# Order of weight and input loads, and split of the norm, in the first stage of a hybrid decoder layer

**Trace summary.** How to read it: one execution, slowest core, us unless ns; L and a number is a source line. 1 busy time by engine, 2 the same in 40 slices (tenths; PEclk the granted TensorE clock), 3 DMA queues, 4 the chain that set the end, 5 groups by cost and what they waited for, 6 DMA issues and landing times.

```text
span 1034.2 us, 17590 instructions; the slowest of 8 cores (1028.1 to 1034.2 us)
## 1 busy us (share of the span) xinstructions
PE 918.8 (89%) x6070; PEld 469.6 (45%) x6070; DVE 567.4 (55%) x758; ACT 525.5 (51%) x849; POOL 296.8 (29%) x283
## 2 busy tenths in 40 slices
PE   1569999998989768965995999999999999999997
PEld 0224447776744343443443444444444444444443
DVE  6445541211128586866787577777777777122222
ACT  1134439999955564554797454545444544211111
POOL 5000002210004652472365244444444332100000
PEclk9969999999989898988998999999999999999999
DMA  9976009882005101043685255444322221242331
GB/s 185 184 173 133 1 10 141 114 126 41 3 21 128 26 2 26 16 63 80 210 236 188 41 82 82 71 67 77 61 37 35 42 42 46 78 139 90 116 123 61
DMA packets 36164, 87.85 MB, mean 85 GB/s; under 512 B 3696, under 2 KB 3984, under 8 KB 35824
## 3 DMA queue, kind: packets, MB, share of 16 engines
q0 software_dynamic: 21456, 41.59, 26.5%
q1 hardware_dynamic: 14624, 45.15, 13.4%
HBM read 111.12 MB, written 16.79 MB: 124 GB/s over the span
## 4 chain that ended last, share of the span: by engine, by line
PE 73%; DMA 7%; ACT 6%; DVE 6%; issue 5%; POOL 2%; DVEq 0%; ACTq 0%; POOLq 0%; SPq 0%
PE ps L1356 30%; PE ps L1432 15%; PE ps L440 6%; PE ps L849 6%; DMA sb_wa<-wada 4%; PE ps L347 3%; PE ps L355 3%; PE ps L457 3%; PE ps L861 3%; DMA sb_OT<-xT 2%; DVE sb_Ym L1141 1%; ACT sb_jkC L1270 1%; PE ps L1259 1%; ACT sb_jkC L1278 1%; DMA sb_FW<-wtv 1%
## 5 line engine op out<-in xcount | busy, mean ns | idle before, releaser
L1356 PE MATMUL ps<-sb_BIGA,sb_AR 128*128 128x512 bf16 x1408 | 305.7, 380 | 0.0
L1389 DVE SCALAR_TENSOR_TENSOR sb_AR<-ps,sb_smalls,sb_AR 128x1024 f32<-128x1024 f32 (+2 forms) x176 | 225.8, 1283 | 87.7 <-ACT sb_AR L1365 78.5
L1356 PEld LDWEIGHTS ps<-sb_BIGA,sb_AR 128*128 128x128 bf16 x1408 | 138.2, 98 | 167.2 <-issue 2.2
L1365 ACT ACTIVATE sb_AR<-ps,sb_smalls 128x1024 f32<-128x1024 f32 x88 | 106.0, 1204 | 158.8 <-PE ps L1356 158.8
L1432 PE MATMUL ps<-sb_wd,sb_G 128*128 128x512 bf16 x704 | 152.1, 379 | 0.0
L521 ACT ACTIVATE sb_ptf<-ps 128x512 bf16<-128x512 f32 (+1 forms) x288 | 135.6, 788 | 4.2 <-PE ps L440 2.9
L1343 POOL TENSOR_TENSOR sb_G<-sb_AR 128x2048 bf16<-128x2048 f32 x22 | 99.7, 4531 | 71.1 <-DVE sb_AR L1389 71.1
L1432 PEld LDWEIGHTS ps<-sb_wd,sb_G 128*128 128x128 bf16 x704 | 68.9, 98 | 83.1
L440 PE MATMUL ps<-sb_AR,sb_KZ 128*128 128x512 bf16 (+1 forms) x320 | 105.0, 348 | 1.2 <-ACT sb_VA L517 0.9
L457 PE MATMUL ps<-sb_VA,sb_ptf 128*128 128x65 bf16 x1088 | 80.0, 193 | 3.1 <-issue 2.6
L1468 DVE SCALAR_TENSOR_TENSOR sb_BIGA<-ps,sb_ssE,sb_BCE 128x1024 f32<-128x1024 f32 x16 | 20.5, 1284 | 109.8 <-ACT sb_ssE L1461 109.8
(11 more groups left out here) (176 smaller groups left out, 1108.7 us busy)
## 6 DMA issues: line engine op xcount, KB each, us to landing
sb_AR<-wup POOLq DMA_DIRECT2D x44, 256.0 KB, 3.8
sb_wa<-wada POOLq DMA_DIRECT2D x36, 256.0 KB, 5.0
sb_OT<-xT SPq DMA_DIRECT2D x4, 2048.0 KB, 18.5
sb_xtC<-x SPq DMA_DIRECT2D x16, 512.0 KB, 5.9
x1s<-sb_x1C SPq DMA_DIRECT2D x16, 512.0 KB, 6.8
sb_BIGA<-x1s SPq DMA_DIRECT2D x16, 512.0 KB, 4.3
out<-sb_BIGA SPq DMA_DIRECT2D x16, 512.0 KB, 2.9
sb_FW<-wfm POOLq DMA_DIRECT2D x24, 256.0 KB, 5.8
```

The source lines that it names most:

```text
L1356: ii = pe.matmul(PS[4 * (w % 2) + blk], W[w % 4][:, kc * 128:(kc + 1) * 128], hblk(kc, blk), start=(kc == 0), stop=(kc == 7))
L1365: act.activation(ACC[w % 3][:, hf * 1024:(hf + 1) * 1024], PSALL[:, o + hf * 1024: o + (hf + 1) * 1024], AF.Identity, bias=smalls[:, C_FCB ...
L1389: dve.scalar_tensor_tensor(ACC[w % 3][:, lo:hi], PSALL[:, o + lo - sh: o + hi - sh], smalls[:, C_FCW + ch * 3 + tap: C_FCW + ch * 3 + tap ...
```

**Timings so far.**

- time, median of 3 runs: 1034.22 us (1033.68 to 1035.98)
- profiled execution: 1035.78 us, span of the slowest core 1034.2 us
- spans of the 8 cores: 1028.1 to 1034.2 us
- TensorE matmul busy: 918.8 us (89%)
- VectorE busy: 567.4 us (55%)
- ScalarE busy: 525.5 us (51%)
- GpSimd busy: 296.8 us (29%)
- x block, SyncE's queue, x4, 2048 KB: median 18.5 us from issue to landing

**Reference program.**

```python
D_MODEL, BATCH, SEQ = 1024, 8, 2048        # FoX: 8 heads x 64, mLSTM: 4 heads x 128, D_FF = 2816

def rmsnorm(x, g):
    y = x * lax.rsqrt(jnp.mean(x * x, axis=-1, keepdims=True) + EPS)
    return y * g

def reference(x, c, w_ada, b_ada, g_pre_mix, ..., w_in, ...):
    mod = jax.nn.silu(c) @ w_ada[l] + b_ada[l]
    sh1, sc1, gt1, sh2, sc2, gt2 = [m[:, None, :] for m in jnp.split(mod, N_MOD, axis=-1)]
    h = rmsnorm(x, g_pre_mix[l]) * (1.0 + sc1) + sh1
    z = h @ w_in[l]
    fq, fk, fv, ff, mq, mk, mv, mi, mf, mo = jnp.split(z, cuts, axis=-1)
    # forgetting attention on fq, fk, fv with gates ff; chunkwise mLSTM on mq, mk, mv, mi, mf, mo
    mix = jnp.concatenate([fox_o, mlstm_o], axis=-1) @ w_out[l]
    x = x + gt1 * rmsnorm(mix, g_post_mix[l])
    # gated ConvFFN: second rmsnorm with sc2, sh2; w_up, causal conv, silu(ua) * ub, w_down
    x = x + gt2 * rmsnorm(y, g_post_ffn[l])
```

**Modification.** The load of the V and gate weights (`WTV`) no longer waits for x block 1 in GpSimd's queue; it follows the eight Q/K chunks at once. SyncE issues x block 2 only when `WTV` has landed. The squares of a block are made in two instructions of four chunks, and the sum on TensorE waits for each half. Scale and shift are done by ScalarE (`act_h`) for four chunks of block 0 and all eight of block 1. In block 0 the squares of block 1 come behind all copies of Q instead of between them, and the sum for block 1 comes behind the first V tile instead of ahead of it. `H_DVE` and `H_ACT` count the chunks that each engine has done by the end of each block.

```diff
--- before.py
+++ after.py
@@ -184,6 +184,8 @@
                 s_rstd = sem("act_rstdA")
                 s_xn = sem("dve_xnA")
                 s_h = sem("dve_hA")
+                s_ha = sem("act_hA")
+                H_DVE, H_ACT = [4, 4, 12, 20], [4, 12, 12, 12]
                 s_wtv = sem("dma_wtv")
                 s_w = [sem(f"dma_wq{i}") for i in range(8)]
                 s_zero = sem("dve_qz_zero")
@@ -252,7 +254,6 @@
                 ROWPS = PSALL[:, 2048:3072].bitcast(BF16)
 
                 with ExitStack() as phW:
-                    SQ = AP(BIGA, 16384, 3 * 512, [[2048, 8], [1, 512]])
                     RSTD = BCE
                     WTV = FW[:, 8192:12416]
                     W = [FW[:, i * 1024:(i + 1) * 1024] for i in range(8)]
@@ -275,11 +276,10 @@
                     pool.memset(onesH[:], 2.0 ** -7).then_inc(s_const, 1)
                     for n, ch in enumerate((4, 0, 5, 1, 6, 2, 7, 3)):
                         pool.dma_start(out=W[ch], in_=d_wfm[ch * 128:(ch + 1) * 128, :]).then_inc(s_w[ch], 16)
-                    pool.wait_ge(s_xb[1], 16)
                     pool.dma_start(out=WTV, in_=d_wtv).then_inc(s_wtv, 16)
                     pool.dma_start(out=cb[:], in_=d_consts).then_inc(s_cb, 16)
                     pool.wait_ge(s_modps, 16)
-                    pool.wait_ge(s_h, 8)
+                    pool.wait_ge(s_h, H_DVE[0])
                     pool.memset(AP(VA, NVA, 64, [[66, 128], [1, 1]]), 1.0).then_inc(s_ones, 1)
                     pool.wait_ge(s_va, 4)
                     for s in range(16, 20):
@@ -299,8 +299,11 @@
                     for blk in range(4):
                         if blk == 1:
                             sp.wait_ge(s_modps, 16)
+                        if blk == 2:
+                            sp.wait_ge(s_wtv, 16)
                         if blk >= 2:
-                            sp.wait_ge(s_h, 8 * (blk - 1))
+                            sp.wait_ge(s_h, H_DVE[blk - 2])
+                            sp.wait_ge(s_ha, H_ACT[blk - 2])
                         sp.dma_start(out=XB[blk % 2].rearrange("p (c t) -> p c t", c=8),
                                      in_=xblk(d_xT, blk)).then_inc(s_xb[blk % 2], 16)
                     sp.dma_start(out=cf[:], in_=d_consts).then_inc(s_cf, 16)
@@ -317,8 +320,9 @@
                     sp.wait_ge(s_bcw, 16)
 
                 def pe_ssum(blk):
-                    pe.wait_ge(s_sq, blk + 1)
                     for kc in range(8):
+                        if kc % 4 == 0:
+                            pe.wait_ge(s_sq, 2 * blk + 1 + kc // 4)
                         i = pe.matmul(PS[4 + blk % 2], onesD[:, :], hblk(kc, 3),
                                       start=(kc == 0), stop=(kc == 7))
                     i.then_inc(s_ssum, 1)
@@ -343,7 +347,12 @@
                             pe.wait_ge(s_w[ch], 16)
                         for kc in range(8):
                             if s == 0:
-                                pe.wait_ge(s_h, 8 * blk + kc + 1)
+                                if blk == 0:
+                                    pe.wait_ge(s_ha if kc % 2 else s_h, kc // 2 + 1)
+                                elif blk == 1:
+                                    pe.wait_ge(s_ha, 4 + kc + 1)
+                                else:
+                                    pe.wait_ge(s_h, H_DVE[blk - 1] + kc + 1)
                             i = pe.matmul(bank, W[ch][:, kc * 128:(kc + 1) * 128], hblk(kc, blk),
                                           start=(kc == 0), stop=(kc == 7))
                         i.then_inc(s_kps if s % 2 == 0 else s_qps, 1)
@@ -375,11 +384,11 @@
                             pe_ssum(0)
                     for blk in range(4):
                         if blk == 3:
-                            pe.wait_ge(s_h, 8 * (blk + 1))
+                            pe.wait_ge(s_h, H_DVE[blk])
                             pe_gates(3)
                         for s in range(12):
                             pe_proj(blk, s)
-                            if blk < 3 and s == (7 if blk == 0 else 2):
+                            if blk < 3 and s == (8 if blk == 0 else 2):
                                 pe_ssum(blk + 1)
                             if blk == 3 and s == 2:
                                 pe.wait_ge(s_cf, 16)
@@ -463,7 +472,22 @@
                     act.wait_ge(s_xb[blk % 2], 16 * (blk // 2 + 1))
                     if blk:
                         act.wait_ge(s_ssum, blk)
-                    act.activation(SQ, XB[blk % 2].rearrange("p (c l) -> p c l", l=512), AF.Square).then_inc(s_sq, 1)
+                    for hf in range(2):
+                        act.activation(AP(BIGA, 16384, 3 * 512 + hf * 8192, [[2048, 4], [1, 512]]),
+                                       XB[blk % 2][:, hf * 2048:(hf + 1) * 2048].rearrange("p (c l) -> p c l", l=512),
+                                       AF.Square).then_inc(s_sq, 1)
+
+                def act_h(blk, c):
+                    act.wait_ge(s_xn, blk * 8 + c + 1)
+                    act.activation(hblk(c, blk), XB[blk % 2][:, c * 512:(c + 1) * 512], AF.Identity,
+                                   bias=modT[:, c:c + 1], scale=der[:, c:c + 1]).then_inc(s_ha, 1)
+
+                def act_v(tt):
+                    act.wait_ge(s_vps, tt + 1)
+                    if tt == 0:
+                        act.wait_ge(s_ones, 1)
+                    act.activation(AP(VA, NVA, tt * 528, [[66, 8], [1, 64]]),
+                                   AP(PSALL, 4096, (tt % 4) * 512, [[64, 8], [1, 64]]), AF.Copy).then_inc(s_va, 1)
 
                 def act_rstd(blk):
                     act.wait_ge(s_ssum, blk + 1)
@@ -487,6 +511,10 @@
                     act.wait_ge(s_const, 5)
                     act_square(0)
                     act_rstd(0)
+                    act.wait_ge(s_der, 1)
+                    act.wait_ge(s_mod, 16)
+                    for c in (1, 3, 5, 7):
+                        act_h(0, c)
                     act.wait_ge(s_zero, 8)
                     for blk in range(4):
                         if blk in (1, 2):
@@ -500,8 +528,6 @@
                         if blk in (1, 2):
                             act_rstd(blk + 1)
                         act_q(blk, 1)
-                        if blk == 0:
-                            act_square(1)
                         act_q(blk, 2)
                         if blk == 3:
                             act.wait_ge(s_rowps, 1)
@@ -509,13 +535,19 @@
                             act.activation(ROWS[0:72, :], ROWPS[0:72, :], AF.Copy).then_inc(s_rows, 1)
                         act_q(blk, 3)
                         if blk == 0:
+                            act_square(1)
+                            act_v(0)
                             act_rstd(1)
-                        for tt in range(blk * 4, blk * 4 + 4):
-                            act.wait_ge(s_vps, tt + 1)
-                            if tt == 0:
-                                act.wait_ge(s_ones, 1)
-                            act.activation(AP(VA, NVA, tt * 528, [[66, 8], [1, 64]]),
-                                           AP(PSALL, 4096, (tt % 4) * 512, [[64, 8], [1, 64]]), AF.Copy).then_inc(s_va, 1)
+                            for c in range(4):
+                                act_h(1, c)
+                            act_v(1)
+                            for c in range(4, 8):
+                                act_h(1, c)
+                            act_v(2)
+                            act_v(3)
+                        else:
+                            for tt in range(blk * 4, blk * 4 + 4):
+                                act_v(tt)
                     for g in range(len(groups)):
                         act.wait_ge(s_s, g + 1)
                         act.activation(PT[g % NPT][:, 0:width(g)], scores(g)[:, 0:width(g)], AF.Exp).then_inc(s_exp, 1)
@@ -619,7 +651,7 @@
                             dve_xn(0, 2 * s - 21)
                     dve.wait_ge(s_der, 1)
                     dve.wait_ge(s_mod, 16)
-                    for c in range(8):
+                    for c in (0, 2, 4, 6):
                         dve_h(0, c)
                     for blk in range(4):
                         if blk == 3:
@@ -629,8 +661,8 @@
                         if blk == 0:
                             dve_kcopy(0, 2)
                             dve_kcopy(0, 3)
-                            for u in range(9):
-                                dve_norm(1, u)
+                            for c in range(8):
+                                dve_xn(1, c)
                         elif blk < 3:
                             dve_norm(blk + 1, 0)
                             dve_norm(blk + 1, 1)
```

**Outcome.** New time over old: 0.9971, so close to no change.

With the change the kernel takes 1030.63 us (median of 11 runs, 1029.05 to 1033.09), beside 1034.57 us for the kernel before on the same chips. The ratio, of means and not of medians, is 0.9971, with a 95% interval of 0.9958 to 0.9985: faster, by 3.0 us (1.6 to 4.3). The forecast was right in direction, and 1030.63 lies in its range, but it promised 7.2 us, more than twice what came.

What follows compares the result with a forecast made beforehand. TensorE was taken to wait for memory; x block 1 and V weights landing at 61 us, plus the chain, ended block 1's first Q/K group at 76.5, 7.5 us less. Forecast 1027.0 us, range 1023.5 to 1031.5.

Steps and rivals of the forecast that it cites:

- What bounds the stretch: Around block 0's end: TensorE idles 4.30 us for squares of x block 1, then until V weights, requested at 59.18, land at 71.56.
- That x block 1 and the V weights land by about 61 us: Loads before block 1: with V weights requested early and x block 2 held back, both land between 58 and 64 us.
- room of 8.9 us: DMA queues, 38 to 60 us: taking x block 2 out of the stretch frees about 8.9 us.
- The 12.4 us of the V weights: DMA queues: the V weights cost at most the 12.4 us they took nearly alone.
- The chain behind the landing: From 61 us: V tile 0 to 64.5, sum to 68, rstd to 69.7, multiplies to about 76, first Q/K group to 76.5.
- the sum, for one: Mean-square sum of block 1 on TensorE, behind V tile 0: 3.6 us at most, to 68 us.
- 7.5 predicted at that point: End of block 1's first Q/K group: about 76.5 us instead of 82.22 plus 1.8, 7.5 us less.
- The way to the other side that the prediction named: x block 1, sharing with V weights, lands late; gain lost and 2 us more, 1036 us; chance of slower 0.04.
- The low clock that was to go with it: TensorE, fed in small pieces, stays at 0.43 against 0.22 us a matmul through V and half of block 1.
- the split of the norm in its chain: Block 1's norm: eight multiplies at 0.65 us with scale and shift beside them on ScalarE, to about 76 us.

**Why the direction was right and the size was not.**

**The main cause.** The change made the kernel 3.0 us faster (ratio 0.9971), since block 1 of the Q/K products no longer waits for V products that wait for V weights. It did not make it 7 us faster, since the V weights, asked for early, take their turns with x block 1 in the DMA engines and delay it by 7.0 us: its squares started 26.2 us after its issue instead of 19.2 (mean of 8 cores), and the norm of block 1, which hangs on it, became the path. With only an eighth of the V weights loaded and nothing else altered, its squares started at 20.9 us and the kernel was 8.1 us faster than before (0.9922, 0.9907 to 0.9937).

**What bounds the stretch: right.** The prediction said that TensorE waits for memory, first for x block 1 and then for V weights asked for too late. The trace of the change has the first V matmul at 63.5 us instead of 71.7.

**That x block 1 and the V weights land by about 61 us: wrong, and this is the step that failed.** The V weights landed at about 63.4 us and x block 1 at 65.55. The step was reasoned from bytes: of the 5.2 MB moved from 38 to 60 us two x blocks would be 4.2, and with the second one held back its 2.1 MB would make room of 8.9 us for both. The split was misread. In the trace of the kernel before the x blocks' queue (q1) moved 3.46 MB in that stretch and the weights' queue (q0) 1.76 MB:

```profile
q1 hardware_dynamic: 1703, 3.46, 53.2%
q0 software_dynamic: 973, 1.76, 50.4%
```

Only about 1.4 MB of x block 2 had moved by 60 us, and it had not been in the way of x block 1: with it held back and nothing else changed, x block 1 was ready at 18.6 us after its issue instead of 19.2. The 12.4 us of the V weights, counted as nearly alone, had x block 2 in them (0.62 MB from 60 to 62 us); alone they took 10.1 us. And the V weights do not take the place of x block 2, they take turns with x block 1. The queues' view of the changed kernel from 55 to 58 us:

```profile
DMA packets 113, 0.59 MB, mean 198 GB/s; under 512 B 1, under 2 KB 1, under 8 KB 56
...
q0 software_dynamic: 59, 0.48, 84.9%
q1 hardware_dynamic: 54, 0.11, 13.5%
```

The 59 packets of the weights took 84.9% of 3 us on 16 engines, 0.69 us each; the 54 of the x block 13.5%, 0.12 us each; 57 of the 113 are over 8 KB. The V weights are 128 rows of 8448 B, 8 for each engine if they are dealt out evenly, so x block 1 loses up to 8 x 0.69 = 5.5 us to them, an estimate from these rows that covers most of the 7.0. With the V weights split into packets an eighth as large, the same bytes in the same place, x block 1 was ready at 22.4 us instead of 26.2. So the size of the packets made 3.8 of the 7.0 us. The other 3.2 are about what the small packets still took: from 52 to 59 us the weights' queue held the engines for 52.8% of the time, 3.7 us, where in the kernel before it held them for 6.0%, 0.4 us (an estimate from these two shares). An uneven spread of work over the engines may have a part in it too: from 62 us to the landing at 65.5 in the changed kernel x block 1 kept them 38.5% busy and the weights 12.2%, which points to engines that ended later than others. How large that part is was not measured.

**The chain behind the landing: right, and a little too long.** The prediction had 15.5 us from the landing to the end of block 1's first Q/K group (61 to 76.5). It took 14.3 (65.55 to 79.85); the sum, for one, took 2.8 us instead of 3.6, as TensorE, busy with V tile 0 just before, came back to the full clock in its second half (four matmuls in 1.76 us at a granted clock of 0.57, four in 1.04 at 1.00). The sum of errors closes: 7.5 predicted at that point, less 4.55 for the landing, plus 1.2 for the chain, is 4.15 us, and the traces have 84.0 against 79.85.

**The way to the other side that the prediction named: half right.** It said that x block 1 lands late by sharing with the V weights; that happened, by 7.0 us, and went into the small chances and not into the sum. The low clock that was to go with it did not last: V tile 0 ran at 0.43 us a matmul and a granted clock of 0.50 (3.57 us for eight, after a wait of 5.9 us), V tiles 1 to 3 at 0.22 and 1.00 (5.34 us for 24). Those are the two levels, 1.2 and 2.4 GHz, and this agrees with the Trainium skill ("TensorE: Matmul & The Clock Gate", Part 1), by which activity releases the throttle.

**The parts need each other.** The order of the loads alone, with the norm as before, gave nothing (0.9994, 0.9981 to 1.0007): x block 1 came 7 us late, and squares in one piece and a norm on VectorE alone took 17.8 us from there to the last matmul of the first group. The faster norm alone, with the loads as before, gave nothing either (1.0009, 0.9988 to 1.0030): the V weights still came last, and as ScalarE copies V tile 0 out ahead of the reciprocal root, the norm waited for them too. Together, the 13.8 us chain leaves part of the earlier V weights as gain. The prediction counted the split of the norm in its chain, and did not say that with this order of the loads there is no gain without it.

**What to carry to other kernels.**

When a load is moved earlier, ask which load it will now run beside, and take the loss from packets and the time of one, not from a sum of bytes: two queues that were both moving here finished nearly the same number of packets (165 and 162), so rows of 8 KB beside rows of 2 KB push the small ones aside. A load that is not urgent can be held back behind the urgent one: with x block 2 asked for only after the V weights and nothing else changed, one wait, the ratio was 0.9964. And a wait that ends last hides the next one: before the change the V and gate products ended at 82.2 us and the norm of block 1 at 76.3, so even an untouched norm left 6 us to be had at most. The end of that norm in the timeline of the kernel before:

```profile
75.34 1.00 DVE L530 TENSOR_SCALAR sb_BIGA<-sb_OT,sb_der,sb_modT 128x512 bf16<-128x512 f32 x2
```

**What the runs showed of the hardware beyond that.**

- A load that casts costs more engine time for what it writes. In the changed kernel from 52 to 59 us 0.98 MB of the casting queue took 84.5% of 7 us, 6.0 us for 1 MB; in the kernel before 1.99 MB of the x blocks took 94.5%, 3.3 us for 1 MB. The view counts the bf16 bytes; as float32 is read, the casting queue reads twice that.
- An x block of 2 MB took 18.6 us from issue with no other block in its queue, and 19.2 with the next block behind it. At its issue the other queue was full of weights: from 38 to 44 us (core 4 of the kernel before) they moved 0.94 MB and the x block, asked for at 38.95, 0.08 MB, none of it before 42.5 us. What that costs the block in the end was not tried.
- Held behind x block 1 and alone in the queues, the V weights still took 10.1 us. For the first 2.2 us after their issue (58.3 to 60.5 us, core 1) no packet moved; then 1.02 MB went in 6.5 us with the engines 97.3% busy, 6.2 us for 1 MB, about the price that they have beside x block 1. So most of that load is engine time, and where it stands in the order only decides who waits for it.
